# One decoder step with attention and expert lookup: v rows gathered from slot 11 on, mixing weights loaded in halves, tile 1's heads moved behind the first gather

## The edit

`SLOT0` goes from 31 to 29 and `LAG` from 20 to 11. Tile 0's heads stay in slots 0 to 15; tile 1's sixteen heads now lie two a slot in the first eight slots with gathers; tiles 2 and 3 follow with one head a slot. Mixing and retrieval of the tiles are set to later slots. The weights of the mixing lie as two column halves in the first half of `WR`, and are loaded for three batches of tiles (0; 1; 2, sample and 3), the halves of `w_out` over those of `w_a` and `w_b`. The second half of `WR` holds all eight v buffers, and v waits for the sample positions' attention alone. Tile 1 loads its query weights one head at a time, as tile 0 does; from tile 2 on they are kept. The banks of attention's transposes and values change from tile 1 on, so that one pair is free for adding up v.

```diff
-SLOT0, LAG = 31, 20
+SLOT0, LAG = 29, 11
 def head_at(t, h):
-    return 26 + 3 * h if t == 0 else SLOT0 + 24 * t + 3 * h
+    if t == 0:
+        return 24 + 3 * h
+    return SLOT0 + {1: 20, 2: 51, 3: 75, SAMPLE: 99}[t] + (3 if t < TILES else 2) * h
...
-        x = i if i < SLOT0 else SLOT0 + (i - SLOT0) // 2
+        x = i if i < NH else SLOT0 + (i - NH) // 2 if i < 2 * NH else SLOT0 + NH // 2 + i - 2 * NH
...
-            put(x, "post", t - 1)
+            put(x if t > 1 else NH, "post", t - 1)
...
-    put(SLOT0 + 17, "post", TILES - 1)
-    for t, (a, b, c, d, e) in {0: (19, 20, 21, 21, 22), 1: (33, 34, 35, 35, 36), 2: (40, 41, 42, 42, 43),
-                               SAMPLE: (44, 45, 46, 46, 47), 3: (48, 49, 50, 50, 51)}.items():
+    put(SLOT0 + 41, "post", TILES - 1)
+    for t, (a, b, c, d, e) in {0: (17, 18, 19, 19, 20), 1: (38, 39, 41, 42, 43), 2: (55, 56, 58, 74, 75),
+                               SAMPLE: (70, 71, 73, 76, 77), 3: (72, 73, 75, 78, 79)}.items():
...
+BATCHES = ((0,), (1,), (2, SAMPLE, 3))
...
-        w_ab = WR[:, 0:8 * D].rearrange("p (k n) -> p k n", k=8)
-        w_out = WR[:, 8 * D:16 * D].rearrange("p (k n) -> p k n", k=KO)
+        w_mix = w_ring
...
-        w_q = WR[:, :].rearrange("p (k n) -> p k n", k=KO)
+        wide = [WR[:, j * 2 * D:(j + 1) * 2 * D] for j in range(4)] + [arena[:, ALL * ZW:ALL * ZW + 2 * D], PP[:, :]]
+        w_q = [w_q0] + [a.rearrange("p (k n) -> p k n", k=KO) for a in wide]
...
-        V = [arena[:, ALL * ZW + j * D:ALL * ZW + (j + 1) * D] for j in range(3)] + [PP[:, 0:D], PP[:, D:2 * D]]
-        V += [Z[:, t, D:2 * D] for t in range(3)]
+        V = [WR[:, (8 + j) * D:(9 + j) * D] for j in range(8)]
...
+            def branch_weights(batch, c):
+                if batch == 0:
+                    filled(sp, "gate", GATES - 1 - (1 - c) * ALL, 0)
+                else:
+                    filled(sp, "out", BATCHES[batch - 1][-1], c, 0)
+                cols = slice(c * CHUNK, (c + 1) * CHUNK)
+                sp.dma_start(w_mix[c][:, 0:4, :], w_a_v[:, :, cols]).then_inc(S[f"ab_in{c}"], 16)
+                sp.dma_start(w_mix[c][:, 4:8, :], w_b_v[:, :, cols]).then_inc(S[f"ab_in{c}"], 16)
+
+            def out_weights(batch, c):
+                filled(sp, "branches", BATCHES[batch][-1], c, 1)
+                sp.dma_start(w_mix[c], w_o_v[:, :, c * CHUNK:(c + 1) * CHUNK]).then_inc(S[f"out_in{c}"], 16)
...
             def fetch_v(s):
                 if s == 0:
-                    pool.wait_ge(S["onorm"], 2 * TILES)
-                    for t in range(3):
-                        pool.wait_ge(stored[t], 32)
+                    pool.wait_ge(S["sO"], DEC)
...
                         for br in range(2):
                             b, landed = take("branches", t, c, br)
                             for k in range(4):
-                                last = nc.tensor.matmul(b[0:n, :], outs[:, 4 * br + k, :], w_ab[:, 4 * br + k, c * CHUNK:(c + 1) * CHUNK],
+                                last = nc.tensor.matmul(b[0:n, :], outs[:, 4 * br + k, :], w_mix[c][:, 4 * br + k, :],
                                                         start=(k == 0), stop=(k == 3))
```

More of the change, by code:

```diff
@@ L171 @@
 MISC0 = 5
+BATCHES = ((0,), (1,), (2, SAMPLE, 3))
+BATCH = {t: i for i, ts in enumerate(BATCHES) for t in ts}
 MIX_ORDER = {t: i for i, t in enumerate((0, 1, 2, SAMPLE, 3))}
@@ L267, in hybrid_step_kernel @@
         vals = kv + [SA[:, s0 + 320:s0 + 320 + KVW]]
-        w_ab = WR[:, 0:8 * D].rearrange("p (k n) -> p k n", k=8)
-        w_out = WR[:, 8 * D:16 * D].rearrange("p (k n) -> p k n", k=KO)
+        w_mix = w_ring
         mT = oT + [KD[:, 0:KO * DEC].rearrange("p (k n) -> p k n", k=KO)]
         gate_a = [GT[:, t, 0:D] for t in range(TILES)] + [Z[:, 1, 0:D]]
-        gate_b = [GT[:, t, D:2 * D] for t in range(TILES)] + [Z[:, 2, 0:D]]
+        gate_b = [GT[:, t, D:2 * D] for t in range(TILES)] + [Z[:, 2, D:2 * D]]
         hidden, resid = gate_a, gate_b
         w_q0 = GT[:, SAMPLE, :].rearrange("p (k n) -> p k n", k=KO)
-        w_q = WR[:, :].rearrange("p (k n) -> p k n", k=KO)
+        wide = [WR[:, j * 2 * D:(j + 1) * 2 * D] for j in range(4)] + [arena[:, ALL * ZW:ALL * ZW + 2 * D], PP[:, :]]
+        w_q = [w_q0] + [a.rearrange("p (k n) -> p k n", k=KO) for a in wide]
+        w_q7 = [a.rearrange("p (k n) -> p k n", k=4) for a in (arena[:, ALL * ZW + 2 * D:ALL * ZW + 3 * D],
+                                                               arena[:, SAMPLE * ZW:SAMPLE * ZW + D])]
         gfin, gffn = Z[:, 3, D:2 * D], GF[:, D:2 * D]
@@ L289, in hybrid_step_kernel @@
         U = [XS[:, (2 + j) * D:(3 + j) * D] for j in range(3)] + [Z[:, 0, 0:D]]
-        V = [arena[:, ALL * ZW + j * D:ALL * ZW + (j + 1) * D] for j in range(3)] + [PP[:, 0:D], PP[:, D:2 * D]]
-        V += [Z[:, t, D:2 * D] for t in range(3)]
-        diag = [Z[:, SAMPLE, j * 512:j * 512 + 8 * R].rearrange("p (s c) -> p s c", s=8) for j in range(2)]
-        wq = [Z[:, 2 + n // 8, 2 * D + n % 8 * TOPK:2 * D + (n % 8 + 1) * TOPK] for n in range(16)]
+        V = [WR[:, (8 + j) * D:(9 + j) * D] for j in range(8)]
+        diag = [Z[:, j, QB:QB + 8 * R].rearrange("p (s c) -> p s c", s=8) for j in range(2)]
         eVu = [Z[:, t, 2 * D:2 * D + SLOTS].bitcast(u32) for t in range(2)]
         hbc = [WR[:, j * D:(j + 1) * D] for j in range(DEC)]
-        junk = O
+        junk, yjunk = O, [Z[:, c, VA:VA + CHUNK] for c in range(2)]
         ss, std, rstd = stats[:, 0:5], stats[:, 5:10], stats[:, 10:15]
@@ L316, in hybrid_step_kernel @@
         free = [sem(f"free{i}") for i in range(8)]
-        for n in ("x_in", "const_in", "w_in0", "w_in1", "wab_in", "wout_in", "wq_in0", "wq_in1", "wq_in2", "wq_in3", "wq0_in", "gffn_in", "gfin_in",
+        for n in ("x_in", "const_in", "w_in0", "w_in1", "ab_in0", "ab_in1", "out_in0", "out_in1", "wq0_in", "gffn_in", "gfin_in",
                   "x_zero", "copies", "stat", "std", "rstd", "xs", "rot", "rot_s", "probs", "pv", "onorm", "merged",
-                  "x_again", "dve", "kvzero", "q_out", "kv_in0", "kv_in1", "q_in0", "q_in1", "v_in0", "v_in1", "v_in2",
+                  "dve", "kvzero", "q_out", "kv_in0", "kv_in1", "q_in0", "q_in1", "v_in0", "v_in1", "v_in2",
                   "qk", "sP", "sE", "sW", "sO", "sT", "hn", "hstat", "hstd", "u_used", "v_used", "gelu", "w", "diag",
@@ L326, in hybrid_step_kernel @@
         u_landed = [sem(f"u_landed{j}") for j in range(UR)]
+        wq_in = [sem(f"wq_in{h}") for h in range(PH)]
+        x_again_in = [sem(f"x_again{t}") for t in range(ALL)]
         v_landed = [sem(f"v_landed{j}") for j in range(VR)]
@@ L356, in nth, with turn_at, values_at @@
             return 5 + 8 * t + hd // 2
+        def turn_at(t, hd):
+            return (2 + hd % 2, 5 + hd // 2) if t == 0 else (2, 13 + NH * (t - 1) + hd)
+        def values_at(t, br):
+            return (6 + br, 5 * (1 - br)) if t == 0 else (3, 13 + 2 * (t - 1) + br)
         @block.sync
@@ L441, in _, with query_weights @@
                     sp.dma_start(gffn, g_ffn.partition_broadcast(P)).then_inc(S["gffn_in"], 16)
[L442 to L454, removed]
+            def branch_weights(batch, c):
[9 more added lines that the diff above has]
+                sp.dma_start(w_mix[c], w_o_v[:, :, c * CHUNK:(c + 1) * CHUNK]).then_inc(S[f"out_in{c}"], 16)
+            def query_weights(n):
+                if n:
+                    filled(sp, "query", (n - 1) // PH, (n - 1) % PH, 0)
+                h = n % PH
                 sp.dma_start(w_q0, w_pq_v[:, :, 2 * h * P:(2 * h + 2) * P]).then_inc(S["wq0_in"], 16)
@@ L459, in x_again, with kept_weights @@
                 n = P if t < TILES else DEC
-                sp.dma_start(gate_b[t][0:n, :], x_p[t * P:(t + 1) * P, :] if t < TILES else x_s).then_inc(S["x_again"], 16)
+                sp.dma_start(gate_b[t][0:n, :], x_p[t * P:(t + 1) * P, :] if t < TILES else x_s).then_inc(x_again_in[t], 16)
+            def kept_weights(h):
+                sp.dma_start(w_q[h], w_pq_v[:, :, 2 * h * P:(2 * h + 2) * P]).then_inc(wq_in[h], 16)
+            branch_weights(0, 0)
+            branch_weights(0, 1)
@@ L462, in _ @@
+            emptied(sp, "gate", GATES - ALL, 0)
+            sp.dma_start(g_scratch, GT[0:DEC, SAMPLE, :]).then_inc(S["g_out"], 16)
+            sp.wait_ge(S["g_out"], 16)
             query_weights(0)
+            out_weights(0, 0)
+            out_weights(0, 1)
             x_again(0)
-            query_weights(1)
-            query_weights(2)
-            query_weights(3)
+            branch_weights(1, 0)
+            branch_weights(1, 1)
+            for n in range(1, 6):
+                query_weights(n)
@@ L467, in _ @@
+            out_weights(1, 0)
+            out_weights(1, 1)
             x_again(1)
-            query_weights(4)
-            filled(sp, "out", 1, 1, 0)
+            query_weights(6)
+            query_weights(7)
+            branch_weights(2, 0)
+            branch_weights(2, 1)
```

(101 more changed lines are left out.)

## The computation

```python
# 512 prompt positions and 8 single sample positions, width 1024, float32
z = rms_norm(x) @ w_in                     # q, k, v of A and B, and two gates
oa, ob = mixers(z)                         # 8 heads A, 8 heads B, width 64; sample: caches
h = x + (sigmoid(ga) * (oa @ w_a) + sigmoid(gb) * (ob @ w_b)) @ w_o      # the mixing
hn = rms_norm(h)
q = (hn @ w_pq).reshape(t, 8, 2, 128)      # per retrieval head: scores against 2 x 128 keys,
experts, gates = product_key_top16(q)      # top 16 of each, top 16 of the sums
u = u_tab[experts]                         # 128 rows of 1024 floats for each position
act = gelu((u * hn).sum(-1))
y = rms_norm(h + (gates * act) @ v_tab[experts])   # again 128 rows for each position
```

## Where the time went without the edit

| | before |
|---|---|
| median of 3 runs | 2147.89 us |
| the profiled execution's own time | 2141.03 us |
| its span | 2139.1 us |
| TensorE busy | 1491.9 us (70%) |
| VectorE busy | 1212.3 us (57%) |
| GpSimd busy | 1109.1 us (52%) |
| ScalarE busy | 365.7 us (17%) |
| queue of the gathers | 612.40 MB, 75.1% of 16 engines' span |
| queue of the other loads and stores | 75.03 MB, 9.9% |

### Its profile

How to read it: one execution, slowest core, us unless ns; L and a number is a source line. 1 busy time by engine, 2 the same in 40 slices (tenths; PEclk the granted TensorE clock), 3 DMA queues, 4 the chain that set the end, 5 groups by cost and what they waited for, 6 DMA issues and landing times.

```text
span 2139.1 us, 19117 instructions
## 1 busy us (share of the span) xinstructions
PE 1491.9 (70%) x5562; PEld 711.8 (33%) x5562; DVE 1212.3 (57%) x3269; ACT 365.7 (17%) x897; POOL 1109.1 (52%) x1081
## 2 busy tenths in 40 slices
PE   6999879886868875566656665656756656654677
PEld 4444435644544432222223222322322222211121
DVE  1014450013766666377878878877778777775300
ACT  1002332222322211001111211211112111110000
POOL 3020000001332236677777777777777777776774
PEclk9999988786778987888888888888778888878799
DMA  9999962313554449999999999999999999999997
GB/s 321 377 317 375 333 218 64 131 71 118 173 204 146 149 141 364 406 396 400 404 395 396 391 410 401 390 396 388 383 399 409 369 400 383 397 394 405 368 402 292
DMA packets 207448, 688.65 MB, mean 322 GB/s; under 512 B 20888, under 2 KB 33080, under 8 KB 207320
## 3 DMA queue, kind: packets, MB, share of 16 engines
q0 software_dynamic: 166912, 612.40, 75.1%
q1 hardware_dynamic: 40432, 75.03, 9.9%
HBM read 682.82 MB, written 72.65 MB: 353 GB/s over the span
## 4 chain that ended last, share of the span: by engine, by line
issue 30%; PE 28%; POOL 20%; DMA 14%; DVE 5%; ACT 2%; SPq 1%; POOLq 0%; DVEq 0%; ACTq 0%
POOL arena L524 14%; DMA XS<-in_peer_u_dram,e_all 10%; PE bank L754 6%; PE bank L871 5%; POOL XS L524 4%; PE bank L957 3%; PE bank L936 3%; POOL PP L524 3%; DMA arena<-in_peer_v_dram,arena 2%; DMA WR<-out_dram 1%; PE bank L977 1%; PE bank L811 1%; PE bank L778 1%; DVE XS L1223 1%; PE bank L857 1%
## 5 line engine op out<-in xcount | busy, mean ns | idle before, releaser
L857 PE MATMUL bank<-arena 128*64 128x512 f32 x1536 | 633.7, 762 | 263.2 <-DMA arena<-in_peer_v_dram,arena 241.0
L524 POOL DMA_INDIRECT XS<-in_peer_u_dram,e_all x384 | 411.3, 1071 | 578.2 <-DVE e_all L1205 262.1
L1223 DVE SCALAR_TENSOR_TENSOR XS<-XS,GT 128x1024 f32<-128x1024 f32 x384 | 467.5, 1225 | 249.4 <-DMA XS<-in_peer_u_dram,e_all 242.1
L857 PE MATMUL bank<-PP,arena 128*64 128x512 f32 x512 | 325.8, 771 | 242.5 <-DMA arena<-in_peer_v_dram,arena 242.4
L524 POOL DMA_INDIRECT arena<-in_peer_v_dram,arena x384 | 402.1, 1047 | 121.9 <-issue 118.1
L857 PEld LDWEIGHTS bank<-arena 128*64 128x64 f32 x1536 | 171.9, 172 | 577.4 <-issue 572.6
L857 PEld LDWEIGHTS bank<-PP,arena 128*64 128x64 f32 x512 | 79.4, 173 | 330.5 <-DVE arena L1262 193.9
L593 ACT ACTIVATE XS<-bank 128x256 f32<-128x256 f32 (+1 forms) x90 | 36.1, 406 | 881.1 <-PE bank L985 579.3
L871 PE MATMUL bank<-WR,XS 128*128 128x512 f32 x320 | 160.3, 660 | 19.3 <-ACT GT L645 18.1
L1223 DVE SCALAR_TENSOR_TENSOR arena<-arena,GT 128x1024 f32<-128x1024 f32 x128 | 156.8, 1225 | 13.0 <-DMA arena<-in_peer_u_dram,e_all 9.3
L524 POOL DMA_INDIRECT PP<-in_peer_v_dram,arena x128 | 126.2, 986 | 42.0 <-issue 39.4
(11 more groups left out here) (194 smaller groups left out, 1679.3 us busy)
## 6 DMA issues: line engine op xcount, KB each, us to landing
out_dram<-in_cache_a_k_dram POOLq DMA_DIRECT2D x8, 4064.0 KB, 50.4
out_dram<-in_cache_a_v_dram POOLq DMA_DIRECT2D x8, 4064.0 KB, 49.9
WR<-in_w_in_dram SPq DMA_DIRECT2D x8, 2048.0 KB, 22.1
GT<-in_w_peer_q_dram SPq DMA_DIRECT2D x8, 1024.0 KB, 5.7
WR<-in_w_peer_q_dram SPq DMA_DIRECT2D x4, 2048.0 KB, 39.5
XS<-in_peer_u_dram,e_all POOLq DMA_INDIRECT x384, 6.6
arena<-in_peer_v_dram,arena POOLq DMA_INDIRECT x384, 6.6
GT<-in_x_prompt_dram SPq DMA_DIRECT2D x8, 512.0 KB
```

The lines of the kernel that those rows point to most:

```text
L524: nc.gpsimd.indirect_dma_start(dst, None, table, bass.IndirectOffsetOnAxis(ap=idx, axis=0))\
L857: last = nc.tensor.matmul(b[c][R * j:R * j + R, :], diag[v // 2 % 2][:, s % 8, :], V[V_AT[s]][:, c * CHUNK:(c + 1) * CHUNK], start=False, ...
L1223: V_.scalar_tensor_tensor(u, u, 1.0, hidden[q // TILE_Q], ALU.mult, ALU.mult, accum_out=dots[:, s // TOPK % 4, s % TOPK:s % TOPK + 1]).the ...
```

## A guess before measuring

It took TensorE's work to bound the eleven and forty slots, and full DMA engines the 79: 493 + 105 + 562 + 79 x 10.65 + 67 + 22 = 2090 us, given as a median of 2095 us, range 2040 to 2150.

## Measured

The edit cost 1.6% of the run time.

| | before | after |
|---|---|---|
| median | 2145.13 us (10 runs, 2125.82 to 2153.81) | 2177.27 us (10 runs, 2167.53 to 2195.63) |
| span of the profiled execution | 2139.1 us | 2176.3 us |
| TensorE busy | 1491.9 us (70%) | 1480.0 us (68%) |
| VectorE busy | 1212.3 us (57%) | 1202.0 us (55%) |
| GpSimd busy | 1109.1 us (52%) | 1156.7 us (53%) |

The kernel became slower: ratio 1.0164, 95% interval 1.0125 to 1.0204. The forecast was 2095 us and faster. Medians here are of all runs; ratios and their intervals are of the fast runs alone, which leaves out a run over 1.5% above the fastest of its kernel.

A forecast was written before the change was run, and what follows sets the result against it.

The forecast's parts named there:

- The first gather some 20 us earlier: Start of the gathers: fifteen heads fewer ahead of it, two added waits for half weights; first u gather at 493 us, before 513.5.
- The gap in the DMA engines ahead of the first v gather: Between 500 and 800 us before: DMA share only 0.44 to 0.55, TensorE 71 to 82% busy, its work order binding.
- The forty slots by TensorE's busy share: First 40 slots of u and v, with attention and mixing: 450 us of TensorE work at 80% busy, 562 us.
- The way in which the time ends on the other side: Forty slots at 71% busy, in-order engines waiting for gathers too: 636 us, 2165 us in all; slower had chance 0.13.
- The weights loaded again, 25 MB: In the forty slots: 24 MB loaded again add 61 us to the gathers' 428 us, still below TensorE's 562 us.
- The eleven slots at 105 us: Slots of u alone after the first gather: some 81 us of TensorE work at 77% busy, 105 us.
- The 79 full slots at 10.65 us: Slots of u and v after the forty, each at the 10.65 us taken from the kernel before, with DMA engines full.
- the slots of v alone: Last 11 slots, after all u gathers: 6.1 us each, 67 us in the sum.
- the sum of 2090 us: Whole kernel: all stages added, against 2139 us of the same sum before; forecast median 2095 us.

## Looking back

### Why the prediction was wrong

**Main cause.** The change made forty slots in which the gathers of v, the u products and a head of attention or a part of the mixing stand in one loop through four engines' fixed orders, and such a slot took 15.0 us on average where a full slot took 10.95 us before. TensorE adds up v first and waits for its landing; the head or the mixing comes behind; VectorE waits for that ahead of its next u products; GpSimd waits for those products ahead of the next gathers. With one edit, v at the end of TensorE's slot, the 40 slots took 508 instead of 599 us and the kernel 2081 instead of 2177 us. With only the heads moved ahead of v it took 2109 us: the 29 slots with heads fell from 425 to 368 us, while the 11 without took 171 us (173 in the change, 146 with all of v last). Putting v last in the kernel before, where no slot with v holds a head, gave 0.5%.

**The first gather some 20 us earlier: right.** It starts 31 us earlier, at 482.4 us; in the runs with other orders or loads behind it, it came between 475 and 489 us.

**The gap in the DMA engines ahead of the first v gather is filled: right, as far as it goes.** v starts 193 us earlier. What is filled early was to be a gain at the end; most of it was spent in the forty slots.

**The forty slots by TensorE's busy share: the step that failed.** The prediction took 450 us of TensorE's work at 80% busy, 562 us. The work was less, 401 us, and the stage longer, 599 us: 67% busy. A busy share carried over from another stage says how that stage's waits fell, and this one has other waits. With the loop opened by v last the same work took 508 us, the DMA engines 1.00 busy; neither 562 nor 599 us follows from any engine's work. The list of each engine's order, read for what waits behind what, would have shown the loop: the adding up of v is placed ahead of the head in every slot, and the kernel before never had both in one slot. The 80% had 54 us to spare over those 508 us, which is why the forecast missed this stage by 37 us only, and not by the loop's 91.

**The way in which the time ends on the other side: right in kind.** The prediction also said that the kernel ends slower if engines that take their work in order wait for gathers, with 636 us for the forty slots and 2165 us in all, at a chance of 0.13. The kind of wait is right, though not as a loop, and it was weighed too lightly. That 2165 lies near the span of 2176.3 us is luck: 636 us is 37 too many for the forty slots, and the eleven slots before and the seventy-nine behind took 70 us more than reckoned.

**The weights loaded again, 25 MB: not the main cause.** Leaving out 21 MB of them alone gave 2161 us, 16 us less; with v last as well, 2069 us, 12 us less than v last alone. Neither difference is clear of the runs' scatter, but in the profiles the forty slots were 20 us shorter each time (579 for 599 us, 488 for 508 us).

**The eleven slots at 105 us:** they took 132 us, with TensorE at 82.4 us as reckoned (81) but busy for 62% and not 77% of the time. This is the same mistake. No v is added up in them, so the loop has no part in it; what binds them was not tried and stays open.

**The 79 full slots at 10.65 us:** they took 884 us and not 841. The price was miscounted. It takes 110 slots to be over at 1984.5 us, but the last two, of the sample positions, start their u gathers at 1991.7 and 2002.0 us. The 110 slots lasted from 807.3 to 2012.2 us, 10.95 us each, which is 24 of the 43 us; the slots of v alone were given those two slots' time in return, which goes with the 10 us less at the end. The other 19 us are a lower rate: a slot moved 4.32 MB at 394 GB/s before and 4.33 MB at 387 GB/s after. Why the rate was lower stays open; the stage took 881 us with v last, so the loop has no part in it.

The terms together: 11 us less at the start, 27 more in the eleven slots, 37 in the forty, 43 in the seventy-nine, 10 less at the end: 86 us over the sum of 2090 us. But it was the loop that made the kernel slower than before: with v last the same stages add up to 2075 us.

### What to carry to other kernels

When work is moved beside other work on engines that run fixed orders, write down for one step what each engine waits for first, and follow it until it comes round; if it comes round, divide the time of the way by the steps it spans, and compare that with the bound by work. In this kernel the wait on a transfer belonged at the end of an engine's step, behind whatever another engine needed from it. A busy share measured in one stage is no rate for another.

### What was not expected of the hardware

A DMA share near full did not mean full rate. In the forty slots the engines were 0.90 busy at 325 GB/s, which is 361 GB/s reckoned to a share of 1.00; with most of the reloading cut it was 0.87 at 307 (353), and with the loop opened 1.00 at 381 GB/s, near the 1.01 at 394 of the full slots before. So the smaller packets of the weights do not explain it. Nor is it special to the loop: u alone, in the kernel before, had 0.50 at 168 GB/s (336). In these rows the lower the share, the less it moved for its size. The Trainium skill, "Perfetto Trace Analysis", section "Identifying the Most-Contended Engine", says to judge DMA by the memory's rate and not by occupancy; this trace agrees, with 0.90 of the time busy at 325 GB/s, where the full slots before had 394.

A gather's row is short beside its transfer: line 573 shows 941 ns (median) for one, while the profile's page gives 6.6 us (median) from issue to landing for v. The Trainium skill, "Perfetto Trace Analysis", section "DMA Instruction — SWDGE (GPSIMD)", says that such a row ends when the descriptors have been written and not when the data has moved; the trace agrees, with those two numbers. It is the landing that has to be followed, and not GpSimd's row: in the loop TensorE stood idle for 177.5 us of the forty slots until v had landed.
